# Routing of a mixture-of-experts layer in batches of three token tiles, with token lists made by one-hot products instead of scattered DMAs

## The chip, the cores and the metric

The kernel runs on one core of one Trainium2 chip. The metric is device time in microseconds (us) of one execution. The five engines are named as the profile names them: PE is TensorE (PEld its weight loads), DVE is VectorE, ACT is ScalarE, POOL is GpSimd, SP is SyncE, which here only issues DMAs.

## What is computed

One layer of a decoder for 1024 prompt tokens and 8 single-token samples. What matters here is the second sub-layer and the router in it (cut from the reference):

```
x = x + gt1 * rms_norm(y, g_post_mix)
h2 = rms_norm(x, g_pre_ffn) * (1 + sc2) + sh2
grp_logits = h2 @ w_router_grp + b_router_grp            # 4 groups
p_g = softmax(grp_logits)[argmax];  g_idx = argmax(grp_logits)
exp_logits = h2 @ w_router_exp + b_router_exp            # 32 experts, 8 per group
top_v, top_i = top_k(exp_logits of group g_idx, 2)
top_w = softmax(top_v) * p_g
f = sum over the 2 experts of top_w * (silu(h2 @ w_gate) * (h2 @ w_up)) @ w_down
x = x + gt2 * rms_norm(f, g_post_ffn)
```

## The kernel before

Tokens are cut in NQ = 9 tiles: tile 0 holds the 8 sample rows, tiles 1 to 8 hold 128 prompt rows each. D_MODEL is 1024, so a row has KD = 8 pieces of 128. The program has four stages one after another: the input projection of v, the f stage (all other input projections, mixing and pooling), the w stage (output projection, residual, h2, routing), and the expert stage (32 experts, one after another), followed by an end stage that weighs and adds the two expert rows of each token. The change lies in the w stage, with one edit that reaches the expert stage. Each engine has its own program, written by hand, and engines wait for each other by semaphores; an engine never overtakes its own order.

**The w stage.** It is written as steps q of a software pipeline (`w_step` on each engine). In step q:

- PE multiplies tile q by `w_out` in two halves of 24 matmuls (`y_half`, L1941); between the halves it turns h2 of tile q-2 (`h2_turn`, 8 transposes, L1951) and makes the places of tile q-3 (`places`, L1962 and L1964: how many earlier tokens chose the same expert). After the second half it makes the logits of tile q-2 (`logits`, L1972).
- DVE first routes tile q-3 (`route_of`, L1557 to L1582, a chain of small operations in which nearly each waits for the one before), then makes the residual x2 of tile q-1 (`residual`, L1521 and L1525), the low part of the next tile's split for the f32 product (`m_low`, L1504), the weights of tile q-3 (`weights_of`, L1589 to L1596), h2 of tile q-1 (`modulate`, L1536 and L1539) and the list slots of tile q-3 (`slots_of`, L1603 to L1620).
- ACT makes the square sums of y and x2 (`y_square` L1113, `x2_square` L1122), the high part of the split (`m_high`, L1107), the copy of the turned h2 out of PSUM (`h2_turned`, L1129) and the exponentials of the router (`exps`).
- POOL makes the reciprocal roots (L807, L809) for the residual and for h2, and then scatters the token numbers of tile q-3 into `token_lists` in device memory, with two indirect DMAs (`scatter`, L874).
- SP loads the tile of the merged activations two tiles ahead (`load_m`, L654), stores h2 (`store_h2`, L663, it waits for `modulate`) and loads x (`load_x`, L648), in this order, and puts the weights of the first experts in between.

After the last tile POOL waits for all scatters, reads the lists back (`lst`, L901), copies the two columns of an expert (`idx`, L908) and gathers the expert's rows of h2 with an indirect DMA (L913).

**The rows of h2.** The router and expert weights are loaded with the channel order d = p*8 + k (partition p, piece k). For the 8 pieces of a transpose to be contiguous, `modulate` writes h2 in the turned order: its inputs are read with a step of 8 elements (`turned`, L1507). So h2, its copy in device memory and the gathered rows all stand in turned order.

**The expert stage.** For each expert PE makes gate and up (`gate_up`, L2012, 16 matmuls that the profile counts as 32), turns the next expert's gathered rows (`turn_in`, L2005, 8 transposes), and makes the down product of the expert before (`down`, L2021).

Steps 4 to 7 of the w stage are a loop (`run_steps`) on every engine, the others are written out.

## Time and profile before

| | us |
|---|---|
| median of 3 runs | 988.62 (988.6 to 989.27) |
| span of the profiled execution | 987.7 |
| w stage, first product of tile 1 to last product of tile 8 | 561.2 to 676.7 |
| from there to the first expert's transposes | 676.7 to 726.0 |
| expert stage on PE, to its last matmul | 726.0 to 929.3 |
| end stage | 929.3 to 987.7 |

The profile is one execution on the chip. The views used below are: the page's busy times; the windows, which give the busy time of each engine and the granted clock of PE in a stretch; the chain of waits, which follows the work that ended last back from instruction to instruction; the timeline, which lists instructions by start; and the groups by line and shape. The profiled span is 0.9 us under the median of the runs.

### The profile page before, as it was taken

The page shows a single profiled execution, that of the slowest core. Times are in us where ns is not written, and L with a number is a line of the kernel's source. Part 1 is how long each engine was busy: PE and PEld are TensorE (multiplying, and loading weights), DVE is VectorE, ACT ScalarE, POOL GpSimd, SP SyncE. Part 2 cuts the span into 40 slices and gives each one's busy share as a digit, 9 for nine tenths or more (in the row PEclk, how much of TensorE's full clock was granted, in tenths as well). Part 3 has the DMA queues.
Part 4 walks back from the last instruction along what each step waited for, and adds up shares of the span by engine and source line. Part 5 has one row for each costly group of instructions (what it writes and reads, how often), then busy time and mean ns, then how long its engine had stood idle before and what let it go on. Part 6 is the DMA issues. An engine that isn't in the chain of part 4 may idle for free. (4 is left out here: it accounts for less than half of the span.)

```text
span 987.7 us, 14037 instructions
## 1 busy us (share of the span) xinstructions
PE 860.5 (87%) x5215; PEld 747.0 (76%) x5215; DVE 443.0 (45%) x740; ACT 267.7 (27%) x360; POOL 174.0 (18%) x264
## 2 busy tenths in 40 slices
PE   7889999999999999999998799895359999999500
PEld 3368889998999999999998487784358888888400
DVE  0367785564252442514423667787601111111175
ACT  2343322313133121322212324232012222222252
POOL 1023330000000000000000211212323333333132
PEclk9999999999999999999999899997569999999855
DMA  9901226506615154251522644423569899982184
GB/s 319 318 3 65 85 78 197 175 2 181 187 53 151 61 157 140 66 164 46 149 81 111 199 169 153 128 72 142 213 240 329 335 333 345 349 305 74 58 316 181
DMA packets 111743, 166.17 MB, mean 168 GB/s; under 512 B 12504, under 2 KB 84280, under 8 KB 110648
## 3 DMA queue, kind: packets, MB, share of 16 engines
q1 hardware_dynamic: 96471, 138.64, 42.1%
q0 software_dynamic: 11264, 21.58, 5.9%
q10 hardware_dynamic: 3960, 5.33, 1.7%
q8 instruction: 28, 0.46, 0.2%
q14 instruction: 20, 0.16, 0.1%
HBM read 147.97 MB, written 34.42 MB: 185 GB/s over the span
## 5 line engine op out<-in xcount | busy, mean ns | idle before, releaser
L1818 PE MATMUL PS<-hT_hi,w_hi 128*128 128x344 f32 x672 | 146.7, 326 | 0.0
L1818 PE MATMUL PS<-hT_lo,w_hi 128*128 128x344 f32 x672 | 142.7, 320 | 0.0
L1818 PE MATMUL PS<-hT_hi,w_lo 128*128 128x344 f32 x672 | 141.6, 319 | 0.0
L2012 PEld LDWEIGHTS PS<-hgT,wgu 128*128 128x128 f32 x1024 | 120.6, 194 | 16.6 <-issue 13.9
L2012 PE MATMUL PS<-hgT,wgu 128*128 128x128 f32 x1024 | 121.1, 277 | 1.6 <-DVE hgT L1673 1.6
L1818 PEld LDWEIGHTS PS<-hT_hi,w_hi 128*128 128x128 f32 x672 | 112.3, 188 | 3.4 <-issue 3.4
L1818 PEld LDWEIGHTS PS<-hT_lo,w_hi 128*128 128x128 f32 x672 | 113.6, 189 | 0.0
L1818 PEld LDWEIGHTS PS<-hT_hi,w_lo 128*128 128x128 f32 x672 | 111.9, 188 | 0.0
L1673 DVE COPY hgT<-PS 128x512 f32<-128x512 f32 x32 | 22.1, 692 | 169.8 <-PE PS L2005 169.8
L1347 DVE TENSOR_TENSOR w_lo<-wraw,w_hi 128x1024 fp32r<-128x1024 f32 x28 | 34.2, 1222 | 85.5 <-ACT w_hi L1032 85.4
L1941 PE MATMUL PS<-wo_hi,mt_hi 128*128 128x512 f32 (+1 forms) x144 | 59.7, 415 | 8.7 <-DVE mt_lo L1504 8.7
L2021 PE MATMUL PS<-wd,actT 128*128 128x512 f32 x128 | 60.3, 593 | 1.2 <-ACT ysb L1199 1.2
L1776 PE MATMUL PS<-wv_hi,ht_hi 128*128 128x512 f32 (+1 forms) x144 | 57.3, 398 | 1.4 <-DVE ht_lo L1305 1.4
L1941 PE MATMUL PS<-wo_lo,mt_hi 128*128 128x512 f32 (+1 forms) x144 | 57.8, 402 | 0.0
L1941 PE MATMUL PS<-wo_hi,mt_lo 128*128 128x512 f32 (+1 forms) x144 | 57.8, 401 | 0.0
L1776 PE MATMUL PS<-wv_lo,ht_hi 128*128 128x512 f32 (+1 forms) x144 | 56.4, 392 | 0.0
L1776 PE MATMUL PS<-wv_hi,ht_lo 128*128 128x512 f32 (+1 forms) x144 | 56.4, 392 | 0.0
L807 POOL TENSOR_SCALAR ms<-ss 128x1 f32<-128x1 f32 (+1 forms) x36 | 18.5, 514 | 205.1 <-ACT xn L977 99.6
L1191 ACT ACTIVATE hgT<-PS 128x512 f32<-128x512 f32 x32 | 19.1, 597 | 125.8 <-PE PS L2005 125.8
L920 POOL DMA_INDIRECT expert_outs<-ysb,idx x32 | 32.2, 1006 | 112.3 <-DMA expert_outs<-ysb,idx 60.6
L2005 PE MATMUL PS<-ident,hg 128*128 128x128 f32 x256 | 34.1, 277 | 14.1 <-DMA hg<-h,idx 14.1
L853 POOL DMA_DIRECT2D merged<-mg x8 | 4.5, 560 | 231.7 <-DVE mg L1495 231.7
(221 smaller groups left out, 1287.4 us busy)
## 6 DMA issues: line engine op xcount, KB each, us to landing
ada_raw<-in_w_ada_dram SPq DMA_DIRECT2D x16, 1024.0 KB, 7.4
wgu<-in_w_exp_gate_dram SPq DMA_DIRECT2D x32, 512.0 KB, 5.0
wgu<-in_w_exp_up_dram SPq DMA_DIRECT2D x32, 512.0 KB, 10.1
wd<-in_w_exp_down_dram SPq DMA_DIRECT2D x32, 512.0 KB, 10.6
wraw<-in_w_in_dram SPq DMA_DIRECT2D x28, 512.0 KB, 7.9
adaV<-in_w_ada_dram SPq DMA_DIRECT2D x8, 1024.0 KB, 12.4
yg<-expert_outs SPq DMA_DIRECT2D x8, 1024.0 KB, 6.5
merged<-mg POOLq DMA_DIRECT2D x8, 516.0 KB, 3.0
```

The lines of the kernel that those rows point to most:

```text
L807: pool.tensor_scalar(tmp, src, scale, EPS, ALU.mult, ALU.add).then_inc(tmp_made, 1)
L853: pool.dma_start(merged_dram[bass.ds(q, 1)].rearrange("a p t -> p (a t)"), mg[:, par, :]).then_inc(mg_out[par], 16)
L920: pool.indirect_dma_start(out_dram, bass.IndirectOffsetOnAxis(idx[s % IX][:, 1:2], 0), ysb[:, s % 2, :], None, bounds_check=2 * TOK - 1, o ...
L1191: act.activation(hgT[par][:, 4:8, :].rearrange("p k n -> p (k n)"), PS[:, 1, :], ACT.Copy).then_inc(hgT_b, 1)
L1347: dve.tensor_tensor(w_lo[hslot][:, :, :], wraw[:, slot], w_hi[hslot][:, :, :].bitcast(F32), ALU.subtract).then_inc(w_lo_made, 1)
L1673: dve.tensor_copy(hgT[par][:, 0:4, :].rearrange("p k n -> p (k n)"), PS[:, 0, :]).then_inc(hgT_a, 1)
L1776: mm = pe.matmul(PS[0:rows, 2 + 2 * par + half, :], a[par][:, k, 0:rows], b[:, k, cols], start=(k == 0 and j == 0), stop=(k == KD - 1 and ...
L1818: mm = pe.matmul(PS[:, REGION[region] + t, 0:THIRD], a[hslot][:, k, :], b[:, k, t * THIRD:(t + 1) * THIRD], start=(k == 0 and j == 0), sto ...
L1941: mm = pe.matmul(PS[0:r, 2 * par + half, :], a[par][:, k, 0:r], b[:, k, half * 512:(half + 1) * 512], start=(n == 0), stop=(n == 3 * KD - 1))
L2005: mm = pe.transpose(banks(0, 2)[:, k * P:(k + 1) * P], hg[par][:, k * P:(k + 1) * P], ident[:, :])
L2012: mm = pe.matmul(PS[:, bank, j * P:(j + 1) * P], wgu_[:, j, k, :], hgt[:, k, :], start=(k == 0), stop=(k == KD - 1))
L2021: mm = pe.matmul(PS[:, 5 + half, :], actT[:, par, :], wd[slot][:, half * 512:(half + 1) * 512], start=True, stop=True)
```

## The change

- The routing (`route_of`, `slots_of`, `weights_of`, `exps`, `places`) handles three tiles at once: tiles 0 to 2, 3 to 5 and 6 to 8. The logits of three tiles stand side by side in one PSUM bank. DVE routes in steps 5, 8 and 11, and makes slots in steps 7 and 10 and once after the steps. Routing now comes after `modulate` in its step instead of ahead of `residual`. Tile 0 is padded to 128 rows, with its unused rows masked.
- h2 is kept in plain order: `modulate` reads and writes contiguous rows. The transposes on PE (`h2_turn`, `turn_in`) read their stationary operand with a step of 8 elements (`every`).
- The scatters of POOL in the steps are gone, and so are the wait for them and the read of the lists. Instead DVE makes one-hot rows of the places (`oh_pos`, 128x768 in bf16) and products of the choice with the token number (`rowid`), PE multiplies them (`lists`, 6 matmuls for three tiles, added up over all tiles in PSUM bank 7), and `lists_of` on DVE turns the sums into `lst`. The scatters remain only in the branch for experts with more than 128 tokens.
- The steps of the w stage are written out on PE, DVE and ACT; on POOL and SP the loop stays.
- Three semaphores of the f stage become one (`gated`), and POOL makes some more constants at the start.

The diff, cut to its core:

```
+        BATCH = [tuple(range(i, i + NB)) for i in range(0, NQ, NB)]
+        ROUTE_STEP = [b[-1] + 3 for b in BATCH]
+        SLOT_STEP = [ROUTE_STEP[0] + 2, ROUTE_STEP[1] + 2]
+        EXP_STEP = [ROUTE_STEP[0] + 1, ROUTE_STEP[1] + 1, ROUTE_STEP[2]]
...
             def w_step(q, par, half, looped):          # POOL
                 if looped or 1 <= q <= NQ:
                     y_root(q - 1, 1 - par, looped or q > 1)
                     x2_root(q - 1, 1 - par, looped or q > 1)
-                if looped or q >= 3:
-                    scatter(q - 3, 1 - par, looped or q > 3)
...
-            pool.wait_ge(scat[0], 32 * 5)
-            pool.wait_ge(scat[1], 32 * 4 + SCAT_IN[1])
-            pool.dma_start(lst[:, :, :].rearrange("p n o -> p (n o)"), LISTS[0:P, :]).then_inc(lst_in, 16)
-            pool.wait_ge(lst_in, 16)
+            pool.wait_ge(list_made, 4)
...
-                    a2, b2 = turned(A2b[:, :]), turned(B2b[:, :])
-                out = straight(h2[0:r, par, :])
+                    a2, b2 = A2b[:, :], B2b[:, :]
+                out = h2[0:r, par, :]
...
-                dve.scalar_tensor_tensor(out, turned(x2_at(q, r)), rs2[0:r, 2 + par:3 + par], a2,
+                dve.scalar_tensor_tensor(out, x2_at(q, r), rs2[0:r, 2 + par:3 + par], a2,
...
+            def lists_of():
+                dve.wait_ge(list_mm, len(BATCH))
+                dve.tensor_reduce(val[:, :], PS[:, 7, 0:2 * NE].rearrange("p (a e) -> p e a", e=NE), AX_X, ALU.add
...
             def w_step(q, par, half, looped):          # DVE
-                if looped or q >= 3:
-                    route_of(q - 3, looped or q > 3)
-                if looped or 1 <= q <= NQ:
-                    residual(q - 1, 1 - par, half - (1 - par), looped or q > 1)
-                if not looped and q > NQ:
-                    slots_of(q - 3, 1 - par, half + par - 2, True)
-                if looped or q + 1 < NQ:
-                    m_low(q + 1, 1 - par, looped or True)
-                if looped or q >= 3:
-                    weights_of(q - 3, looped or q > 3)
-                if looped or 1 <= q <= NQ:
-                    modulate(q - 1, 1 - par, looped or q > 1)
-                if looped or 3 <= q <= NQ:
-                    slots_of(q - 3, 1 - par, half + par - 2, looped or q > 3)
+                if q in SLOT_STEP:
+                    slots_of(SLOT_STEP.index(q))
+                if 1 <= q <= NQ:
+                    residual(q - 1, 1 - par, half - (1 - par), q > 1)
+                if q in ROUTE_STEP:
+                    logits_of(ROUTE_STEP.index(q))
+                if q + 1 < NQ:
+                    m_low(q + 1, 1 - par, True)
+                if 1 <= q <= NQ:
+                    modulate(q - 1, 1 - par, q > 1)
+                if q in ROUTE_STEP:
+                    route_of(ROUTE_STEP.index(q))
+                if q in SLOT_STEP:
+                    weights_of(SLOT_STEP.index(q))
...
+            def every(ap, k):
+                return ap.rearrange("q (p k) -> q k p", k=KD)[:, k, :]
...
-                    mm = pe.transpose(banks(4, 2)[:, k * r:(k + 1) * r], h2[0:r, par, k * P:(k + 1) * P],
-                                      ident[0:r, 0:r])
+                    mm = pe.transpose(banks(4, 2)[:, k * r:(k + 1) * r], every(h2[0:r, par, :], k), ident[0:r, 0:r])
...
+            def lists(b):
+                pe.wait_ge(oh_made, b + 1)
+                for j, q in enumerate(BATCH[b]):
+                    for k in range(2):
+                        mm = pe.matmul(PS[:, 7, 0:2 * NE], oh_pos[:, j * 2 + k, :],
+                                       rowid[:, j, k, :, :].rearrange("p a e -> p (a e)"),
+                                       start=(q == 0 and k == 0), stop=(q == NQ - 1 and k == 1))
+                mm.then_inc(list_mm, 1)
...
+                if q + 1 in SLOT_STEP:                 # PE
+                    places(SLOT_STEP.index(q + 1))
+                if q in SLOT_STEP:
+                    lists(SLOT_STEP.index(q))
...
-                    mm = pe.transpose(banks(0, 2)[:, k * P:(k + 1) * P], hg[par][:, k * P:(k + 1) * P], ident[:, :])
+                    mm = pe.transpose(banks(0, 2)[:, k * P:(k + 1) * P], every(hg[par][:, :], k), ident[:, :])
```

What this does to the order on two engines. On DVE, before, from the residual to the slots in one step (x and xw: residual; e, pg, rw, wts: weights; h2buf: `modulate`; mp, mrun, tidu: slots):

```order
465 L1521 SCALAR_TENSOR_TENSOR x_193<-PS,rs_120,G1b 128x1024
466 L1525 TENSOR_TENSOR x_193<-x_193,xw 128x1024
467 L1589 TENSOR_SCALAR e_95<-e_93 128x1
468 L1590 RECIPROCAL pg<-se 128x1
469 L1592 RECIPROCAL rw<-e_95 128x1
470 L1594 TENSOR_TENSOR wts<-rw,pg 128x1
471 L1596 TENSOR_TENSOR wts<-wts,e_93 128x1
472 L1536 SCALAR_TENSOR_TENSOR h2buf<-x_193,rs_120,A2b 128x1024
473 L1539 TENSOR_TENSOR h2buf<-h2buf,B2b 128x1024
474 L1603 TENSOR_TENSOR mp<-PS,m_86 128x64
475 L1606 TENSOR_TENSOR mrun<-mrun,mb 128x32
```

On DVE, now, around the last tile (mb to rowid: the end of routing tiles 3 to 5; then residual and `modulate` of tile 8; then their slots):

```order
346 L1610 TENSOR_TENSOR mb<-m_202 128x96
347 L1611 TENSOR_TENSOR dm<-etop 128x3
348 L1612 CAST gid<-gix 128x3
349 L1613 CAST ei<-eix 128x6
350 L1614 TENSOR_TENSOR rowid<-m_202,in_tile 128x6x32
351 L1616 TENSOR_TENSOR rowid<-m_202,of_tile 128x6x32
352 L1536 SCALAR_TENSOR_TENSOR x_182<-PS,rs_109,G1b 128x1024
353 L1540 TENSOR_TENSOR x_182<-x_182,xw 128x1024
354 L1551 SCALAR_TENSOR_TENSOR h2buf<-x_182,rs_109,A2b 128x1024
355 L1554 TENSOR_TENSOR h2buf<-h2buf,B2b 128x1024
356 L1624 TENSOR_TENSOR m_202<-PS,m_202 128x192
```

Nothing of the routing stands between the last residual and the last h2 any more; the small operations of three tiles stand in one block, three times as wide.

On PE, before, what follows the last product of tile 8 (L1972: logits, L1951: transposes of h2, L1962 and L1964: places, L1996: the count):

```order
1290 L1972 MATMUL PS<-wr,h2T 128x40 x8
1291 L1951 MATMUL PS<-ident,h2buf 128x128 x8
1292 L1962 MATMUL PS<-mb,upper 128x32
1293 L1964 MATMUL PS<-mrun,ones 128x32
1294 L1972 MATMUL PS<-wr,h2T 128x40 x8
1295 L1951 MATMUL PS<-ident,h2buf 128x128 x8
1296 L1962 MATMUL PS<-mb,upper 128x32
1297 L1964 MATMUL PS<-mrun,ones 128x32
1298 L1972 MATMUL PS<-wr,h2T 128x40 x8
1299 L1962 MATMUL PS<-mb,upper 128x32
```

On PE, now, from the last logits to the first expert's transposes (L2001: transposes of h2, L2038: logits, L2012 to L2017: places, L2025: lists, L2066: the count, L2075: transposes of gathered rows):

```order
1392 L2001 MATMUL PS<-ident,h2buf 128x128 x8
1393 L2038 MATMUL PS<-wr,h2T 128x40 x8
1394 L2025 MATMUL PS<-rowid,oh_pos 128x64 x6
1395 L2012 MATMUL PS<-mb,upper 128x32
1396 L2017 MATMUL PS<-mrun,ones 128x32
...
1402 L2014 MATMUL PS<-mb,ones 128x32 x2
1403 L2017 MATMUL PS<-mrun,ones 128x32
...
1405 L2075 MATMUL PS<-ident,hg_220 128x128 x8
```

The last logits no longer stand behind a places product that waits for a routing on DVE; the places of the last three tiles and the lists come after them.

## Rows read from the trace of the kernel before

**Rows 1.** The page, part 1: busy us, share of the span and instructions per engine.
```profile
PE 860.5 (87%) x5215; PEld 747.0 (76%) x5215; DVE 443.0 (45%) x740; ACT 267.7 (27%) x360; POOL 174.0 (18%) x264
```

**Rows 2.** Windows: stretch, its us, busy us (count) per engine, PEclk, DMA share, GB/s.
```profile
680.00:700.00 20.00, 7.22 (x34) 6.16 (x34) 14.38 (x61) 4.05 (x10) 6.91 (x10) 0.51 0.39 139
```

**Rows 3.** Chain of waits, one step of the w stage: start us, us, what.
```profile
646.07 2.07 DVE h2buf L1536
...
651.62 5.11 DMA mt<-merged
...
658.49 1.20 DVE mt_lo L1504
...
660.78 0.16 DVE wts L1596
660.94 2.07 DVE h2buf L1536
```

**Rows 4.** Timeline of PE: start us, us, engine, line, operation, count, [idle before, releaser].
```profile
600.31 2.07 PE L1972 MATMUL PS<-wr,h2T 128*128 128x40 f32 x16 [1.69 <-ACT h2T L1129]
...
646.76 1.87 PE L1972 MATMUL PS<-wr,h2T 128*128 128x40 f32 x16
654.02 1.04 PE L1951 MATMUL PS<-ident,h2buf 128*128 128x128 f32 x8
655.88 0.19 PE L1962 MATMUL PS<-mb,upper 128*128 128x32 bf16 x1 [0.82 <-DVE mb L1581]
661.51 1.87 PE L1972 MATMUL PS<-wr,h2T 128*128 128x40 f32 x16
```

**Rows 5.** Timeline of all engines where tile 8's product ends.
```profile
676.34 0.39 PE L1941 MATMUL PS<-wo_hi,mt_lo 128*128 128x512 f32 x1
...
676.85 1.02 ACT L1113 ACTIVATE x<-PS 128x1024 f32<-128x1024 f32 x1 [1.25 <-PE PS L1941]
...
681.91 1.05 POOL L874 DMA_INDIRECT token_lists<-tidu,lrow  x1 [6.20 <-DVE lrow L1616]
```

**Rows 6.** The same, from tile 8's root to the first expert's transposes.
```profile
684.30 0.23 POOL L807 TENSOR_SCALAR ms<-ss 128x1 f32<-128x1 f32 x1
...
685.27 1.28 DVE L1521 SCALAR_TENSOR_TENSOR x<-PS,rs,G1b 128x1024 f32<-128x1024 f32 x1
...
692.30 2.03 DVE L1539 TENSOR_TENSOR h2buf<-h2buf,B2b 128x1024 f32<-128x1024 f32 x1
...
703.28 3.61 PE L1972 MATMUL PS<-wr,h2T 128*128 128x40 f32 x16
...
706.92 0.20 DVE L1557 TENSOR_TENSOR lg<-PS,biasr 128x40 f32<-128x40 f32 x1 [0.62 <-PE PS L1972]
...
710.70 0.19 DVE L1581 TENSOR_TENSOR mb<-m 128x32 bf16<-128x32 f32 x1
...
719.68 0.18 POOL L908 COPY idx<-lst 128x2 uint32<-128x2 uint32 x1 [1.59 <-DMA lst<-token_lists]
...
725.98 1.97 PE L2005 MATMUL PS<-ident,hg 128*128 128x128 f32 x8 [14.08 <-DMA hg<-h,idx]
```

**Rows 7.** Groups by shape, DVE, w stage: line, tiles, shapes, count | busy us, mean ns | idle.
```profile
L1539 DVE TENSOR_TENSOR h2buf<-h2buf,B2b 128x1024 f32<-128x1024 f32 x8 | 17.0, 2123 | 0.3
...
L1525 DVE TENSOR_TENSOR x<-x,xw 128x1024 f32<-128x1024 f32 x4 | 4.9, 1225 | 0.1
```

**Rows 8.** Groups by shape, PEld, 745 to 900 us, columns as in rows 7.
```profile
L2012 PEld LDWEIGHTS PS<-hgT,wgu 128*128 128x128 f32 x805 | 93.9, 192 | 12.0 <-issue 11.5 <-DVE actT L1682 0.5
L2005 PEld LDWEIGHTS PS<-ident,hg 128*128 128x128 f32 x205 | 23.3, 141 | 0.0
```

**Rows 9.** Chain of waits, one expert: start us, us, what.
```profile
742.09 3.57 PE PS L2012 x32
745.66 0.87 PE PS L2005 x8
746.53 1.72 PE PS L2021 x4
```

More of the change, by code:

```diff
@@ L867, in x2_root @@
                 root(q + NQ, ss2[0:r, c], ms2[0:r, c], 1.0 / D, sum2_made, sum2_mean, rs2[0:r, c], sum2_root)
-            def scatter(q, par, looped):
-                r = rows_of(q, looped)
-                wait_apart(pool, slot_made, q + 1, pool_passed)
-                for k in range(2):
-                    pool.indirect_dma_start(list_dram, bass.IndirectOffsetOnAxis(lrow[par][k][0:r, :], 0),
-                                            tidu[0:r, par, k, :], None).then_inc(scat[par], 16)
             def w_step(q, par, half, looped):
@@ L890, in _ @@
                 pool.memset(t[:, :], 0.0).then_inc(hg_zero, 1)
-            for q in range(NQ + 1, NQ + 3):
-                w_step(q, q % 2, q // 2, False)
             pool.wait_ge(hg_zero, HG)
@@ L940, in _ @@
             with pool.If(fullest > P):
+                for q in range(NQ):
+                    r = rows_of(q, False)
+                    for k in range(2):
+                        pool.indirect_dma_start(list_dram, bass.IndirectOffsetOnAxis(lrow[0:r, q, k:k + 1], 0),
+                                                tidu[0:r, q, k, :], None).then_inc(o_list, 16)
                 with pool.Fori(1, NQ) as c:
@@ L1078, in f_step @@
                 act.wait_ge(blk_mm, q * 3 + (NG + 2))
-                wait(act, m2_made, q)
+                wait(act, gated, q * 3)
                 act.wait_ge(spare_read, q + 1)
@@ L1177, in w_step @@
                     h2_turned(q - 2, par, looped or q > 2)
-            run_steps(act, w_step, 0, NQ + 3, 4, 8)
+                if q in EXP_STEP:
+                    exps(EXP_STEP.index(q))
+            for q in range(NQ + 3):
+                w_step(q, q % 2, q // 2, False)
             act.wait_ge(lg_mm, NQ)
@@ L1660, in _ @@
             dve.wait_ge(rows_made, 4)
-            run_steps(dve, w_step, 1, NQ + 3, 4, 8)
+            dve.wait_ge(consts, 4)
+            dve.memset(lg[:, 0, :], 0.0).then_inc(route, 1)
+            done_route += 1
+            dve.wait_ge(route, done_route)
+            for q in range(1, NQ + 3):
+                w_step(q, q % 2, q // 2, False)
+            slots_of(len(BATCH) - 1)
+            lists_of()
+            weights_of(len(BATCH) - 1)
             dve.wait_ge(cnt_mm, 1)
-            dve.tensor_reduce(most[:, :], PS[:, 7, 0:NE], AX_X, ALU.max).then_inc(cnt_made, 1)
+            dve.tensor_reduce(most[:, :], PS[:, 6, CNT_AT:CNT_AT + NE], AX_X, ALU.max).then_inc(cnt_made, 1)
             dve.wait_ge(cnt_made, 1)
@@ L1967, in logits, with places @@
-            def logits(q, par, looped):
-                r = rows_of(q, looped)
+            def places(b):
+                pe.wait_ge(m_made, b + 1)
+                wait(pe, mrun_made, b)
+                wait(pe, mp_made, b)
+                for j, q in enumerate(BATCH[b]):
+                    at = POS_AT + j * NE
+                    last = j == 0 and b == 0
+                    mm = pe.matmul(PS[:, 6, at:at + NE], upper[:, :], mb[:, q, :], start=True, stop=last)
+                    for i in range(j):
+                        mm = pe.matmul(PS[:, 6, at:at + NE], ones[:, :], mb[:, BATCH[b][i], :], start=False,
+                                       stop=(b == 0 and i == j - 1))
+                    if b > 0:
+                        mm = pe.matmul(PS[:, 6, at:at + NE], ones[:, :], mrun[:, :], start=False, stop=True)
+                mm.then_inc(pos_mm, 1)
@@ L1969, in logits @@
                 pe.wait_ge(h2T_made, q + 1)
-                wait(pe, lg_made, q)
+                wait(pe, lg_made, b)
+                wait(pe, mp_made, sum(at <= q + 2 for at in SLOT_STEP))
                 for k in range(KD):
-                    mm = pe.matmul(PS[0:r, 6, 0:NL], h2T[:, par, k, 0:r], wr[:, k, :], start=(k == 0),
+                    mm = pe.matmul(PS[0:r, 6, at:at + NL], h2T[:, par, k, 0:r], wr[:, k, :], start=(k == 0),
                                    stop=(k == KD - 1))
```

353 lines of the change are left out of this document (192 added, 161 removed).

## The prediction, made before the changed kernel ran

> **What bounds the kernel now.** The page's busy times come first [rows 1]: PE is busy 87% of the span, so the change can earn only where PE is not. The windows say where that is: between 680 and 700 us PE works 7.2 of 20 us at a granted clock of 0.51 [rows 2], the lower of its two levels (1.2 GHz), which it took after PE had begun to wait. The timeline bounds the hole: tile 8's last product ends at 676.34 + 0.39 = 676.73 [rows 5], the first expert's transposes start at 725.98 [rows 6]. In these 49.3 us PE does little, and the change rewrites nearly all that the others do in them.
>
> Ahead of the hole the w stage takes 676.73 - 598.62 = 78.1 us for tiles 4 to 8 (598.62 is where the logits at 600.31 began to wait, 1.69 us earlier [rows 4]), 15.6 a tile. Two loops of nearly one length hold it. PE's own: one step is 661.51 - 646.76 = 14.75 us [rows 4], of which 0.82 is a wait for `mb` of DVE and about 0.1 the two places products; without both it would be 13.85. And a loop through SP, a DMA and ACT, in the chain of waits [rows 3]: `modulate` starts at 646.07, behind it SP issues the load of `mt` at 651.62, which takes 5.1, then `mt_lo` on DVE at 658.49, the last of the weights at 660.78, and the next `modulate` at 660.94: 14.87 us. Behind the hole PE bounds: an expert costs 3.57 + 0.87 + 1.72 = 6.16 us with no idle time [rows 9].
>
> **The change part by part.**
>
> (a) `modulate` contiguous. Now its second operation takes 2.12 us and the same operation on contiguous f32 rows of the same shape 1.22 [rows 7]; the first is as long (2.07 in [rows 3]). Two per tile: 4.2 becomes 2.5, 1.7 less, on the SP loop in every step and once on the path in the hole.
>
> (b) Routing in batches and after `modulate`. The SP loop loses (a) and most of the way from `mt_lo` to `modulate` (660.94 - 658.49 - 1.20 = 1.25, weights and waits), and ends near 12: what is late next is PE. PE's wait for `mb` goes from all steps; places come once before tile 8 ends (6 small products after tile 6), `lists` once (6 more): at 0.1 us for two, as above, 0.3 each, 0.6 together. Five tiles then take 5 x 13.85 + 0.6 = 69.9 us against 78.1: **8.2 us saved**. In them go the loop's branch on DVE, the 1.69 us wait at 600.31 and the slow clock after it. DVE has the room: in its fullest step residual 2.5, `mt_lo` 1.2, `modulate` 2.5 and a routing of some 6.7 make 12.9, under 13.85, and the wait for the routing (places) stands a whole step later on PE. Bounds: 4 (one wait stays per step) and 9.5.
>
> (c) The hole. I count from E, the end of tile 8's product. Before: E = 676.73, and `idx` is copied at 719.68 [rows 6]: 43.0 us. After:
> - Root. The square on ACT starts 0.1 after E [rows 5] and takes 1.2 with its readout. Before, POOL then stood in the scatter at 681.91 [rows 5], which waits for DVE's `lrow`, and began the root only at 684.30 [rows 6]. Without scatters it follows at once: 684.30 to 685.27 is 0.97 for the root, so the residual can start at E + 2.5. DVE's routing of tiles 3 to 5, ahead of it, is over at about the same time.
> - The residual starts at 685.27 and h2's second operation at 692.30 [rows 6]: 7.03, of which 2.1 is h2's first operation, now 1.2. With the second one at 1.2, h2 is ready 7.35 after the residual starts: E + 9.9 (before E + 17.6).
> - PE and ACT until the last logits. ACT copies tile 7's turned h2 behind the square of tile 8 (at about E + 6.5, 1.0), then tile 7's logits at the low clock, 3.6 [rows 6], places of tiles 3 to 5 (9 small products, 0.8), transposes of tile 8 (2.0, the low-clock figure [rows 6]), copy 1.0, logits 3.6: E + 18.9. DVE's slots of tiles 3 to 5 and POOL's fills of `hg` lie beside this.
> - Routing tiles 6 to 8. For one tile 706.92 to 710.70 + 0.19 = 3.97 [rows 6]. An operation costs about 1.04 ns per element beyond its start (1.22 us for 1024, 0.19 for 32 [rows 6, 7]). Three tiles add eight small repeats (max and index search) at about 0.1 to 0.15 and some 500 elements: 1.5. `mb` at E + 24.5.
> - Places (0.9) beside the `rowid` products; slots: 192 elements 0.35, a sum of 192 0.4, the one-hot compare of 768 elements 0.95, with waits 1.9; `lists` 0.8 beside sums on DVE that last 1.5; then four small dependent steps of `lists_of` 1.3; `idx` copied: E + 29.9.
>
> So 43.0 becomes 29.9: **13.1 us saved**. None of the new operations has a row of its own; if each is half as long again as the nearest row says (11 us of work), it is 7.5, if all waits between them shrink too, 15.
>
> (d) Gather after `idx`: unchanged, 725.98 - 719.68 = 6.3. The weights of experts 3 to 5 are issued behind the last h2, 20 us ahead of it instead of 25, and are in by then.
>
> (e) Costs hidden. The extra constants on POOL lie at the start, where POOL waits for x. Joining three semaphores moves no wait. The written-out steps of the w stage need more instructions than the loop; no row shows a wait for them at the other written-out steps, so I put it at nothing (bound: 1 us).
>
> (f) **Strided transposes.** `every` makes PE load its stationary operand with a step of 32 bytes: 8 loads a turn, 7 turns ahead of E (two more in the hole, at the low clock and beside waits), 31 in the expert stage, where a turn costs 0.87 [rows 9], 109 ns per transpose, with nothing of PE idle. No row shows a strided load on PE. What speaks for cheap: a load of 128 columns shows as 141 ns in a turn and as 192 in `gate_up` [rows 8], and that longer one still keeps a pace of 3.57/32 = 112 ns [rows 9]. So a strided load may be some 50 ns longer and cost nothing. What speaks against: on DVE the step of 8 takes 2123 ns against 1225 [rows 7], 0.88 ns more per element and 2.07 in all. At 2.07 ns per element a load of 128 takes 265 ns, 156 over the pace, 1.25 us a turn. Ends of the range: nothing, and 38 x 1.25 = 47 us. I take nothing: DVE's ratio (1.7 times) on the part of the load that grows with columns (192 - 141 = 51 ns is what doubling the per-column time does) still stays within 192. The price between, a load at half the rate of the slower loads (2 x 107 = 214 ns), is 0.85 a turn, 32 us.
>
> The Trainium skill (Advanced Engine Details and Errata, Memory Cachelines) says that SBUF is read in lines of 16 bytes, and that at least two accesses must fall on one line to hide its latency. A step of 32 bytes gives one. On DVE the trace agrees, with 2.12 against 1.22. By that rule taken over to PE one to one the sum would end in rival 1, by the loads' spare time in the forecast.
>
> **The sum.** 987.7 - 8.2 - 13.1 = 966.4 for the profiled execution, and with the 0.9 by which the median stands above it **967**. The range of this case is 961 to 973.
>
> **The rivals.**
>
> 1. *The strided loads set PE's pace.* Place: the 31 turns in the expert stage, then the 7 before. It decides from 21.3/38 = 0.56 us a turn, that is from a load of 109 + 70 = 179 ns: above it the kernel is slower than before. At 214 ns 967 + 32 = 999; at DVE's 265 ns 967 + 47 = 1014. For: the DVE rows, and no idle time behind the turns. Against: the 51 ns of room. Chance 0.17 for about 999 (985 to 1005) and 0.09 for about 1014.
>
> 2. *The hole shrinks by half only.* The chain of wide operations is slower than its parts, or POOL's four fills of `hg`, which now start right after h2's first operation, hold DVE's casts, so that slots and weights of tiles 3 to 5 push the last logits. Then (c) gives 5 to 7 instead of 13, and (b) 5: 976 (973 to 984). For: no row shows operations of this width. Against: the last logits leave DVE 6 us of room. Chance 0.12.
>
> 3. *The step stays at 14.8.* The SP loop is not shortened, as `mt`'s load waits for something else than h2's store; then (b) gives 2 and (c) 13: 973. It lies at the edge of the forecast's range. Chance 0.05.
>
> **How the numbers follow.** Forecast 0.57, rival 1 0.26, rival 2 0.12, rival 3 0.05. The low end is 961. On the high side the range goes over rivals 2 and 3 and the 999 case to 1003; left out are the 1014 case and some edges, about 0.17. A measurement of this kernel can tell 0.2% (2 us) from no change. Faster by more: forecast, rivals 2 and 3 and a little of rival 1 below 986.6: 0.74. Within 0.2%: 0.02. Slower: 0.24. The likeliest case's own range is 961 to 973.
>
> **What the profile after would show.** (a) Both operations of `modulate` near 1.25 us. (b) Steps on PE 13.9 us apart from tile 4 on, places in one of them only, no idle time ahead of them. (c) POOL's root within 1 us of the square's end; h2 of tile 8 ready 10 us after its product; `idx` copied 30 us after it, with DVE's work from logits to `lst` about 11 us. (f) The turn in the chain of waits: 0.87 us as before; 1.7 would be the 214 ns case, 2.1 DVE's pace, and an expert 7.0 or 7.4 instead of 6.16. The prediction is wrong if a turn costs over 1.4 us, or if DVE's last routing takes twice the 5.5 us.

## The result, and the profile after

The changed kernel takes **959.46 us** (median of 4 runs, 958.21 to 962.58), the kernel before, run beside it, 988.94 (988.6 to 989.84). The ratio is 0.9705, with a 95% interval of 0.9687 to 0.9722: 29.5 us less. The forecast was 967, from 961 to 1003. The direction was right and the saving was larger than the range allowed for: the time lies 1.5 us below its low end.

The page of the changed kernel, the span, the busy times, and the slices of PE's clock:

```profile
span 960.9 us, 13628 instructions
...
PE 859.2 (89%) x5240; PEld 749.0 (78%) x5240; DVE 410.5 (43%) x582; ACT 267.5 (28%) x354; POOL 153.8 (16%) x258
...
PEclk9999999999999999999999999999589999999855
```

PE's busy time has not moved (860.5 before, [rows 1]), and the span has lost 26.8 us. So what was won is time in which PE was idle. The clock dips in the slices from 673 to 721 us, where the hole is, and again in the end stage.

**The w stage.** The chain of waits, tiles 3 to 8 (start us, us, what):

```profile
597.08 1.71 PE PS L2038 x16
...
610.71 1.71 PE PS L2038 x16
...
653.45 0.17 PE PS L2025 x6
...
660.07 5.49 PE PS L1987 x24
```

Nothing but PE is left in it (left out are its products between the logits and turns shown). One step is 610.71 - 597.08 = 13.63 us. Tile 8's product ends at E = 660.07 + 5.49 = 665.56, so tiles 4 to 8 take 665.56 - 597.08 = 68.5 us against 78.1 before ([rows 4, 5]), and `lists` costs 0.17.

**The hole.** The chain of waits from E on:

```profile
667.90 1.29 DVE x L1536
...
672.68 3.63 PE PS L2038 x16
...
676.55 1.80 PE PS L2001 x8
...
683.13 0.29 DVE lg L1572
683.45 0.32 DVE gtop L1581 x3
...
683.95 0.43 DVE gix L1585 x3
...
686.84 0.26 DVE mb L1610
...
691.63 0.19 POOL idx L922
```

The root follows the square at once, and the residual starts at E + 2.3. `idx` is copied at 691.63, E + 26.1 (before E + 43.0). The two operations of `modulate` stand in the timeline of DVE:

```profile
672.76 1.28 DVE L1551 SCALAR_TENSOR_TENSOR h2buf<-x,rs,A2b 128x1024 f32<-128x1024 f32 x1 [2.32 <-POOL rs L839]
674.08 1.23 DVE L1554 TENSOR_TENSOR h2buf<-h2buf,B2b 128x1024 f32<-128x1024 f32 x1
```

They took 2.07 and 2.12 us [rows 3, 7]. `h2` is ready at 675.31, E + 9.75. The turn behind it starts only at 676.55, because PE was still at tile 7's logits (672.68 to 676.31) and the places.

**The expert stage**, chain of waits, the first experts:

```profile
697.26 1.99 PE PS L2075 x8
...
700.05 6.66 PE PS L2082 x32
...
712.21 0.88 PE PS L2075 x8
...
714.82 3.57 PE PS L2082 x32
```

The first turn comes 5.6 us after `idx` (before 6.3). The first gate_up takes 6.66 us, where it took 5.24 before: the granted clock in the stretch around it (700 to 706.8 us, before 728 to 734) was 0.56 now and 0.69 before, so PE was at its low clock for longer. From then on an expert costs 3.57 + 0.89 + 1.72 = 6.18 us, 0.02 more than in [rows 9]. The loads, groups by shape from 735 to 870 us, show what the step of 32 bytes costs (line, tiles, shapes, count, busy us, mean ns):

```profile
L2082 PEld LDWEIGHTS PS<-hgT,wgu 128*128 128x128 f32 x697 | 81.4, 192 | 10.5 <-issue 10.1 <-DVE actT L1728 0.5
L2075 PEld LDWEIGHTS PS<-ident,hg 128*128 128x128 f32 x176 | 21.4, 191 | 0.0
```

A strided load takes 191 ns instead of 141 [rows 8], which is what every load of gate_up takes, and PE's pace hardly shows it.

**Where the 26.8 us of the profiled executions are.** Tile 3 ends 1.5 earlier (598.62 to 597.08). Tiles 4 to 8 give 9.6, E to `idx` gives 16.9, and from `idx` to the last product of the experts it is 210.9 instead of 209.6, 1.3 back. The end stage is 58.4 us in both. That makes 26.7. The 1.5 can't be told from the spread between runs: in a later run with the same code up to there, tile 3's logits start at 593.00 (experiment 3), 4 us earlier than here. But it need not be nothing either: this mark lies at 593.0 to 597.5 in the changed kernel and its eight variants, and at 596.6 to 599.0 in the kernel before and its four. The changed kernel's profiled execution was its slowest (962.58), which is why the medians are 29.5 apart.

### The profile page after: what moved, and what is told of

It is laid out like the page before. It is cut to its first block and busy times, and to the rows that moved or that the text cites. A ratio compares the mean times of both kernels' runs of the same rounds, so it can differ in the third digit from the quotient of the medians.

```text
span 960.9 us, 13628 instructions
## 1 busy us (share of the span) xinstructions
PE 859.2 (89%) x5240; PEld 749.0 (78%) x5240; DVE 410.5 (43%) x582; ACT 267.5 (28%) x354; POOL 153.8 (16%) x258
## 5 line engine op out<-in xcount | busy, mean ns | idle before, releaser
L1368 DVE TENSOR_TENSOR w_lo<-wraw,w_hi 128x1024 fp32r<-128x1024 f32 x28 | 34.2, 1222 | 84.7 <-ACT w_hi L1052 84.7
L837 POOL TENSOR_SCALAR ms<-ss 128x1 f32<-128x1 f32 (+1 forms) x36 | 11.7, 326 | 242.6 <-ACT xn L997 96.2
L1220 ACT ACTIVATE ysb<-PS 128x1024 f32<-128x1024 f32 x32 | 32.8, 1025 | 32.9 <-PE PS L2091 32.9
## 6 DMA issues: line engine op xcount, KB each, us to landing
adaV<-in_w_ada_dram SPq DMA_DIRECT2D x8, 1024.0 KB, 11.1
```

The lines of the kernel that those rows point to most:

```text
L1220: act.activation(ysb[:, par, :], banks(5, 2), ACT.Copy).then_inc(ysb_made, 1)
L1368: dve.tensor_tensor(w_lo[hslot][:, :, :], wraw[:, slot], w_hi[hslot][:, :, :].bitcast(F32), ALU.subtract).then_inc(w_lo_made, 1)
```

## The experiments

Times are set against the kernel before on the same chip, which took 989.5, 988.7 and 988.4 us in the three groups of runs. E is always the end of tile 8's product. "Tiles 4 to 8" runs from the end of tile 3's product to E.

**1. The rows: undone alone, and done alone.** The changed kernel with `modulate` turned again and contiguous transposes:

```diff
-                out = h2[0:r, par, :]
+                out = straight(h2[0:r, par, :])
...
-                dve.scalar_tensor_tensor(out, x2_at(q, r), rs2[0:r, 2 + par:3 + par], a2,
+                dve.scalar_tensor_tensor(out, turned(x2_at(q, r)), rs2[0:r, 2 + par:3 + par], a2,
...
-                return ap.rearrange("q (p k) -> q k p", k=KD)[:, k, :]
+                return ap.rearrange("q (k p) -> q k p", k=KD)[:, k, :]
```

> The changed kernel with one part undone: modulate writes h2 with the turned order again (both of its operations strided on VectorE), and the transposes read contiguous columns. Batches, order and lists on chip stay. Theory (the saving is PE setting the pace of the w stage, and a shorter serial chain behind tile 8; strided loads are free): modulate's two operations are 2.1 us each again instead of 1.2, which is 1.7 us once, in the chain behind tile 8's product; in the steps before it the loop over mt's load has 1 to 2 us to spare, so the step stays near 13.6; the turns get 0.02 us shorter each, 0.7 in all. Time 959.5 + 1.7 - 0.7 = 960.5, at most 962. Rival A (contiguous modulate is what made the steps shorter): 1.7 us in each of five steps too, 967 to 969. Rival B (the strided loads do cost, hidden in other differences): 957 or less.

Measured: **962.17**, ratio 0.9718 (0.9693 to 0.9743), at the edge of the theory and far from rival A. The interval overlaps that of the changed kernel, so the time alone does not show the part's price; the trace does, below. The kernel before with the same part done alone (the diff the other way round, on the old functions):

> The kernel before with this part of the change alone: modulate contiguous, transposes read with a step of 32 bytes. Theory: 1.8 us less in the chain behind tile 8's product, and at most 0.5 a step ahead of it, since PE's own step of 14.75 us with its wait for mb is nearly as long as the loop over mt's load; 0.7 more for 38 turns. 989 - 1.8 - (0 to 2.5) + 0.7: 985.5 to 988. Rival A (contiguous modulate carries the w stage): 1.7 less in each step, 980 or less. Rival B (strided loads cost): not faster than 989.

Measured: **976.07**, ratio 0.9863 (0.9838 to 0.9888), 13.5 us less, where my theory gave 1 to 3.5. The rival was the nearer one. Its chain of waits in the w stage:

```profile
626.22 1.71 PE PS L1976 x16
...
639.97 1.71 PE PS L1976 x16
```

A step is 639.97 - 626.22 = 13.75 us with one routing in every step, and PE waits for next to nothing. Tiles 4 to 8 take 68.7 us against 78.1, and E to `idx` is 38.2 against 43.0. So contiguous rows alone buy nearly the whole gain of the w stage (9.4 of 9.6 us). And the other run shows that the batches without them buy nearly as much: tiles 4 to 8 take 70.0 us there, and E to `idx` 29.0 against 26.1 in the changed kernel. The loop that sets the pace is then the one over `mt`'s load:

```profile
608.40 2.11 DVE h2buf L1557
...
614.07 4.84 DMA mt<-merged
...
622.15 2.11 DVE h2buf L1557
```

622.15 - 608.40 = 13.75, over PE's own 13.63, and the five steps average 14.0. The two parts overlap: 13.5 alone, 27.4 for the rest alone, together 29.5 and not 41.

**2. What was the loop of the kernel before?** Three edits of it tell. First GpSimd's scatter of tile 5 behind tile 8's roots:

```diff
+                if not looped and q == NQ:
+                    scatter(q - 4, par, True)
-                if looped or q >= 3:
+                if looped or q >= 3 and q != NQ - 1:
                     scatter(q - 3, 1 - par, looped or q > 3)
```

> The kernel before with one thing moved: the scatter of tile 5 stands on GpSimd's queue behind the roots of tile 8 instead of ahead of them. Theory (the root of tile 8 stood 2.4 us behind the scatter's wait for lrow): the residual starts about 2 us earlier and idx is made as much earlier, 986.5 to 987. Rival (VectorE, with slots and weights of its own, is late anyway): the residual starts when VectorE is free, 988.5 to 989.5.

Measured: **989.66**, ratio 1.0001 (0.9988 to 1.0014). The residual still starts 8.5 us after E. Moving the scatter gained nothing, since VectorE was late itself, and its chain of waits shows the queue that it had to get through:

```profile
643.92 2.08 DVE h2buf L1538
...
648.10 0.26 DVE mp L1605
...
649.71 0.21 DVE lg L1559
...
653.78 1.29 DVE x L1523
...
658.81 2.08 DVE h2buf L1538
```

This is a second loop of 658.81 - 643.92 = 14.89 us, on VectorE alone but for the square and root: `modulate` 4.2, slots 1.6, routing 4.1, residual 2.6, and 2.4 until the root and the weights are done. The kernel before runs through the same loop ahead of tile 8. It is as long as the loop over `mt`'s load [rows 3], and the turned rows are in both. That is why 1.7 us less in `modulate` puts both under PE's 13.75.

Second, the order alone: one routing per step still, but behind `modulate` (and, not shown, `places` at the end of PE's step and `exps` last on ScalarE).

```diff
                     modulate(q - 1, 1 - par, looped or q > 1)
                 if looped or 3 <= q <= NQ:
+                    route_of(q - 3, looped or q > 3)
+                    weights_of(q - 3, looped or q > 3)
                     slots_of(q - 3, 1 - par, half + par - 2, looped or q > 3)
```

> The kernel before with the order alone changed, up to tile 8: routing of one tile still in every step, but on VectorE behind modulate, the places products on PE at the step's end, the Exp of ScalarE last. Behind tile 8's product all as before. Theory (the wait for mb and the routing ahead of modulate made the steps long): steps of 13.7 to 14.2 us instead of 14.8 to 15.6, so 4 to 8 us less: 981 to 985. Rival (only batches make room on VectorE, or the loop over mt's load waits for something else): steps as before, 988 to 990.

Measured: **1022.57**, ratio 1.0329 (1.0305 to 1.0353), 33 us slower. Neither theory had that. The chain of waits of one step:

```profile
598.84 2.07 DVE h2buf L1538
...
608.72 0.23 DVE lrow L1618 x2
...
611.30 0.86 POOL token_lists L874
...
612.50 0.58 POOL rs L809
```

The slots now end far behind `modulate`, GpSimd's two scatters wait for them, and the roots of the next tile stand behind the scatters: a serial loop through three engines, about 20 us a step. Third, the same order with the scatter a step later:

```diff
-                if looped or q >= 3:
-                    scatter(q - 3, 1 - par, looped or q > 3)
+                if looped or 4 <= q <= NQ:
+                    scatter(q - 4, par, looped or q > 4)
```

> The kernel before with the order alone changed, as in the run that took 1022.6, and GpSimd's scatter of a tile's lists one step later, behind the roots of the next tile. In that run a step took 20.3 us: modulate, routing, slots, two scatters of GpSimd, and only behind them the roots of the next tile. Theory: without the scatter in that loop a step is bound by PE again, 13.75 us, or by the loop over mt's load with the strided modulate, up to 14.2; five steps of it are 7 to 9 us less than before, 980 to 983. Rival (VectorE's queue is the longer loop, scatter or not): steps above 15, 990 or more.

Measured: **1000.39**, ratio 1.012 (1.0096 to 1.0145). The scatter was two thirds of the harm (22 of 33 us), but the order still loses: the time and the steps (17.8 us on average) are those of the rival, though its cause, VectorE's queue alone, is not what the trace shows. Tiles 4 to 8 take 89.1 us. In PE's timeline the gaps ahead of a tile's products are 11.1, 4.3 and 4.2 us in three of the five steps, where 1.7 is what the logits need, and the half behind such a gap takes 7.0 to 8.4 us instead of 5.7. The chain of waits goes there from VectorE's routing through `places` to the logits (3.56 us, the low clock) and to the next product. Which of these links decides I did not separate. The order by itself is not what helps.

**3. The order in the changed kernel.** Routing of a batch back ahead of `mt_lo` and `modulate`:

```diff
                     logits_of(ROUTE_STEP.index(q))
+                    route_of(ROUTE_STEP.index(q))
                 if q + 1 < NQ:
                     m_low(q + 1, 1 - par, True)
```

> The changed kernel with the routing of a batch back ahead of mt_lo and modulate on VectorE. Theory: in the two steps that have a routing (4.5 us with its rowid products) modulate comes that much later, and with it h2, the load of mt and mt_lo; the loop over the load has 1.5 to 2 us to spare, so PE waits 2 to 3 us in each: 963 to 966. Rival (VectorE's work has room enough wherever it stands): 959 to 960.

Measured: **959.19**, ratio 0.9707 (0.9687 to 0.9727): no difference, the rival was right. Its chain of waits:

```profile
593.00 1.71 PE PS L2037 x16
...
655.99 5.49 PE PS L1986 x24
```

Tiles 4 to 8 take 655.99 + 5.49 - 593.00 = 68.5 us, the same as in the changed kernel. With contiguous rows and a routing in one step of three, VectorE has so much room that it does not matter where the routing stands.

**4. The lists.** The changed kernel with its batches, but the lists scattered to DRAM by GpSimd and loaded back:

```diff
-            pool.wait_ge(list_made, 4)
+            scatter(1)
+            scatter(2)
+            pool.wait_ge(scat, 32 * NQ)
+            pool.dma_start(lst[:, :, :].rearrange("p n o -> p (n o)"), LISTS[0:P, :]).then_inc(lst_in, 16)
+            pool.wait_ge(lst_in, 16)
```

> The changed kernel with one part undone: the token lists go through DRAM again, by two indirect DMAs of GpSimd for each tile and one load back at the end; batches of three, plain rows and the order stay. No one-hot products, no rowid. Theory (the lists on chip are what makes the last batch cheap): from lrow, at about 25 us behind tile 8's product, six scatters of 1 us each on GpSimd, 2.1 for the last to land, 2.0 for the load back: idx at 35 to 36 us behind the product instead of 26, less 1 us for the operations left out: 967 to 969. Rival (the gain behind tile 8 is from batches and order alone): 960 to 963.

Measured: **972.12**, ratio 0.9829 (0.9805 to 0.9852). The chain of waits behind the last routing:

```profile
689.52 0.18 DVE lrow L1644
689.97 0.95 POOL token_lists L911
...
696.28 2.13 DMA token_lists<-tidu,lrow
...
699.03 2.00 DMA lst<-token_lists
701.08 0.19 POOL idx L940
```

From `lrow` to `idx` it is 11.6 us. In the changed kernel it is 1.9 (`lrow` at 689.73), beside 1 us for the one-hot compare ahead of it. E to `idx` is 701.08 - 665.7 = 35.4 us, as expected, against 26.1. Some 0.7 of that is the root of tile 8, which stood behind the first batch's scatters (2.1 behind E, not 1.4); the rest of the 9.3 us hangs on the lists on chip. But it is the price of scatters in batches, six in a row: in the kernel before, with two behind the last routing, `lrow` to `idx` is 7.3 us (712.37 to 719.68), not 11.6. The time came out 3 to 5 us above the expectation. By the profiled spans the two kernels are 9.7 us apart and by their medians 12.7, so the spread between executions can account for it.

**5. The clock in the hole.** In the changed kernel PE was busy for 4.16 of the 10 us from 680 on, and the granted clock was at its lower level. The windows view (stretch, its us, busy us and count of PE, PEld, DVE, ACT, POOL, then PEclk, DMA share, GB/s):

```profile
680.00:690.00 10.00, 4.16 (x36) 3.89 (x35) 6.39 (x38) 1.04 (x7) 0.00 (x0) 0.50 0.97 390
```

I added products that nobody reads, in each gap of PE:

```diff
+            def fill(n):
+                for _ in range(n):
+                    pe.matmul(PS[:, 2, 0:P], ident[:, :], ident[:, :], start=True, stop=True)
...
+                if q >= NQ:
+                    pe.wait_ge(y_scaled, NQ - 1)
+                    fill(52 if q == NQ else 8)
...
+            fill(34)
             places(len(BATCH) - 1)
+            fill(18)
             lists(len(BATCH) - 1)
...
+            fill(55)
             turn_in(0, 0, 0)
+            fill(5)
```

> The changed kernel with products added that nobody reads: ident times ident, 128 columns, into a bank of PSUM that is free at this point, 52 of them between tile 8's product and the logits of tile 7, and 8, 34, 18, 55 and 5 in the later gaps until the first expert's gate_up. In the changed kernel the turn of tile 8 takes 1.95 us, the last logits 3.64, the first expert's turn 1.99 and its gate_up 6.66, against 0.89, 1.71, 0.89 and 3.57 at the high clock, and tile 7's logits 3.63. Theory (these lengths are the clock, which falls to its lower level when PE waits): all five at their high-clock lengths; 1.1 + 1.9 + 1.1 + 3.1 on the path, 1.1 more from tile 7's logits, which delay tile 8's turn: 8 us less, 951 to 953. Rival A (they are long for another reason, such as fresh weights or transfers beside them): lengths as before, and the added products only delay: 960 to 963. Rival B (the clock stays high, but the added products stand in the way of real ones): 4 us less, 955 to 957.

Measured: **968.27**, ratio 0.9787 (0.976 to 0.9814), 9 us slower than the changed kernel. Its chain of waits:

```profile
665.66 11.61 PE PS L2047 x104
...
708.42 0.88 PE PS L2087 x8
...
710.42 3.57 PE PS L2094 x32
```

The clock part held: the last gate_up in the fence is the first expert's, at 3.57 instead of 6.66, its turn 0.88 instead of 1.99, and the logits 1.71 instead of 3.63. The fill part did not: each product of `ident` with itself is two instructions (x104 for 52), 223 ns and not 109, and the fills ran past their gaps. That is rival B's mechanism, at a larger price than it gave. Two more runs: one with the copy of tile 7's turned `h2` ahead of tile 8's square on ScalarE,

```diff
+                if q == NQ:
+                    h2_turned(q - 2, par, True)
                 if looped or 1 <= q <= NQ:
                     x2_square(q - 1, 1 - par, half - (1 - par), looped or q > 1)
-                if looped or 2 <= q <= NQ:
+                if 2 <= q < NQ:
```

> The changed kernel with one swap on ScalarE's queue behind tile 8's product: the copy of tile 7's turned h2 stands ahead of the square of x2 of tile 8. In the changed kernel tile 8's turn starts 1.1 us behind its h2, since tile 7's logits and the places products stand ahead of it on PE. Theory: tile 7's logits are done before h2 of tile 8 is ready, the turn starts with it, 1.1 us less: 958.4, and idx 25.0 us behind the product instead of 26.1. Rival (the copy delays the square, and with it h2): idx no earlier, 959.5 or a little more.

measured **958.76**, ratio 0.9681 (0.9649 to 0.9714). In its trace E is 665.79 and `idx` 690.83, so E + 25.0, as the theory had it. The time can't tell 1.1 us. The other with this swap and the same fills (10, 42, 8, 34, 18, 55, 5):

> Both edits at once: the swap on ScalarE and PE kept busy with products that nobody reads. Theory: with logits at the high clock the swap has little left to give, 951 to 952.5. Rival: the products added ahead of tile 8's turn (42) run into it, and nothing is gained over the kernel with added products alone, or a us lost.

measured **970.74**, ratio 0.9814 (0.9791 to 0.9838); its theory rested on the same wrong 109 ns, and its rival came out: nothing gained over the added products alone. With the fills cut to fit (6, 22, 4, 17, 9, 31, 3):

> The swap on ScalarE with PE kept busy again, but with half as long a fill: each added product of ident with itself took 223 ns (two instructions of 112 each) where 109 had been counted on, so the earlier fills ran past the waits they should fill. Now 6, 22, 4, 17, 9, 31 and 3 products. In the kernels with added products the turn of tile 8 took 0.97, the last logits 1.71, the first expert's turn 0.88 and its gate_up 3.57. Theory: with the fills no longer in the way, these lengths stay and idx comes about 21 to 22 us behind tile 8's product instead of 26.1; the first gate_up is 3.1 us shorter; 8 us less than the changed kernel: 951 to 953. Rival (fills of this length let the clock fall, or still delay): 956 or more.

Measured: **954.42**, ratio 0.9658 (0.963 to 0.9685), about 5 us less than the changed kernel by the two ratios, and the fastest version of this study. It holds the swap too: against the swap alone (0.9681) the intervals overlap, and it is the marks in the traces that show what the fills add. Its windows and its chain of waits:

```profile
680.00:690.00 10.00, 9.29 (x92) 8.79 (x91) 7.44 (x40) 1.04 (x7) 1.57 (x3) 1.00 0.99 391
```

```profile
674.77 0.91 PE PS L2003 x8
...
676.78 1.99 PE PS L2040 x16
...
687.27 0.20 POOL idx L922
...
688.48 5.22 DMA hg<-h,idx
...
695.73 3.81 PE PS L2096 x32
```

E is 663.8 here. `idx` comes at E + 23.5, where the swap alone had 25.0 and the theory 21 to 22: the fill ahead of tile 8's turn still ran 1.2 us past `h2` (ready at 673.6), and behind the last logits the work is on VectorE, where the routing takes the same 3.97 us (678.79 to 682.76) at either clock. From the first turn to the end of the experts it is 3.7 us less (201.6 against 205.2), and the gather took 5.2 instead of 4.4. So 2.6 + 3.7 - 0.9 = 5.4 of the 8 expected.

**6. The step of the loads.** The changed kernel with 24 more transposes per expert:

```diff
+                    flat = wgu[s][:, :, :, :].rearrange("p j k n -> p (j k n)")
+                    for k in range(KD):
+                        pe.transpose(banks(0, 2)[:, k * P:(k + 1) * P], flat[:, k * P:(k + 1) * P], ident[:, :])
+                    for k in range(KD):
+                        pe.transpose(banks(0, 2)[:, k * P:(k + 1) * P], every(flat[:, 0:D], k), ident[:, :])
+                    for k in range(KD):
+                        pe.transpose(banks(0, 2)[:, k * P:(k + 1) * P],
+                                     flat.rearrange("q (p k) -> q k p", k=2 * KD)[:, k, :], ident[:, :])
```

> The changed kernel with 24 transposes more for each expert, ahead of its gate_up, on tiles of weights, their results never read: 8 with contiguous columns, 8 with a step of 32 bytes, 8 with a step of 64 bytes. Theory (a step costs TensorE's load nothing that shows): 0.87 to 0.90 us for each set of eight, 85 us more in all, 1045. Rival (a step of more than one line costs more, as on VectorE where 32 bytes cost 1.7 times): the set with 64 bytes at 1.3 us or more, 1056 or later.

Measured: **1046.34** (one run). The chain of waits, the three sets ahead of one expert:

```profile
772.64 0.87 PE PS L2104 x8
773.52 0.89 PE PS L2106 x8
774.41 0.91 PE PS L2108 x8
```

Contiguous 0.87, a step of 32 bytes 0.89, of 64 bytes 0.91; their loads take 140, 191 and 195 ns in the groups. The theory held.

## Why the prediction was right and where it was wrong

(a) **Contiguous modulate**: right as a size (1.28 and 1.23 us for the 1.22 foreseen), wrong as a role. It was priced as a help to the loop over `mt`'s load. Alone, it takes the whole waiting out of the w stage (experiment 1), because it shortens that loop and the equally long one on VectorE (experiment 2).

(b) **w stage**: 8.2 forecast, 9.6 measured, just past its upper bound of 9.5. The mis-sized terms are PE's own step, 13.63 instead of 13.85 (5 x 0.2), and places with `lists`, where a bf16 product of 32 or 64 columns costs about 0.03 us and not the 0.05 that "0.1 us for two" gave (0.32 for the twelve, not 0.6). In the step, the wait for `mb` and the places were taken as 0.82 + 0.1; in the timelines of PE the product behind the turn starts 1.92 us after the turn before (654.02 to 655.94) and 0.81 now (617.81 to 618.62), so they cost 1.1. "Routing behind modulate" as a cause fell: batches have room anywhere (experiment 3), and single routings behind `modulate` cost 33 us (experiment 2). The prediction named one loop where there were two of 14.9 us. That its size came so near with the causes weighed like this is in part luck: either of the two parts alone gives most of it.

(c) **The hole**: 13.1 forecast, 16.9 measured, outside the 7.5 to 15 given. This is the step that failed: its chain was right, and its terms for work that no row showed (the wide routing, places, slots and lists) were mis-sized, all too dear. With these 3.8 us the forecast would have been 963, and its low end, kept 6 us below it, 957. Along its own marks, in us after E, with the value before worked out from [rows 5, 6]:

| | before | forecast | after |
|---|---|---|---|
| residual starts | 8.5 | 2.5 | 2.3 |
| `h2` of tile 8 ready | 17.6 | 9.9 | 9.75 |
| last logits done | 30.2 | 18.9 | 17.5 |
| `mb` | 34.2 | 24.5 | 21.5 |
| `idx` copied | 43.0 | 29.9 | 26.1 |

The chain and its first half were right. Three terms were too dear. Places, nine products in 0.24 (676.31 to 676.55) and not 0.8, with an earlier copy and a turn of 1.80, made 1.4. The routing of three tiles was put at 5.5 us and took 687.10 - 683.13 = 3.97, exactly the time of one tile before. The two further tiles add 0.14 to `gtop` (0.32, against 0.18 for one tile in the chain of experiment 2's kernels) and 0.27 to `gix` (0.43 against 0.16): most of a small operation is its start and the wait for the one ahead of it, which three tiles share. And the copies `gid` and `ei` and the difference `dm`, which stood in that chain, stand behind `mb` now, which the prediction did not count. Slots and lists took 4.5 instead of 5.4. The 15 us for "if all waits between them shrink too" had the right idea and too small a size. Its reading that the scatter ahead of the root cost 2.4 us was wrong as a cause: without it the residual starts no earlier (experiment 2). It was VectorE's queue of `modulate`, slots and routing. Both went in the change, so that the sum did not suffer was luck.

What the hole's 16.9 us are made of, in us, with one part of the change added after another:

| | E to `lrow` | `lrow` to `idx` | E to `idx` |
|---|---|---|---|
| before | 35.6 | 7.3 | 43.0 |
| plain rows (experiment 1) | 31.1 | 7.1 | 38.2 |
| batches too, lists scattered (experiment 4) | 23.8 | 11.6 | 35.4 |
| lists on chip too (the change) | 24.2 | 1.9 | 26.1 |

How much is the batches' and how much the lists' depends on the order of the rows: batches make the scatters dearer (six in a row, 4.5 more), and the lists take that back together with the 5.2 that two scatters, the wait and the load had cost. Single routings with lists on chip were not run.

And some 3.1 of the 7.3 us by which batches shorten the way to `lrow` are a cost of the kernel before that the prediction did not see. The timeline of the kernel before, GpSimd's clearing of the four buffers `hg` (3.65 us for the four) and VectorE's routing of tile 7 beside it:

```profile
698.66 3.65 POOL L890 MEMSET hg<- 128x1024 f32 x4
...
699.02 3.32 DVE L1572 CAST ei<-eix 128x2 f32<-128x2 uint32 x1
```

The cast takes 0.17 us elsewhere. Here it ends at 702.34, 0.03 us after the clearing, and it stands in the chain of waits that leads to the last logits. The same is seen with plain rows alone (3.32 us, ending 0.02 after the clearing) and with the scatter moved (3.13, 0.02 after). In the changed kernel the clearing starts right behind the first operation of tile 8's `modulate` (674.18 to 677.81), no cast falls into it, and the operations beside it have their usual length. Rival 2 named this very meeting as a danger of the new order. It was a cost of the old one. With the scatters gone from GpSimd's queue the clearing comes earlier and misses the casts, which nobody had planned: that is luck. No run moved the clearing alone; the 3.1 is 3.32 less 0.17, read from the chain.

(d) **Gather**: 6.3 forecast, 5.6 measured. (e) **Hidden costs**: no row shows any. (f) **Strided transposes**: "may be some 50 ns longer and cost nothing" was 50 ns longer, 141 to 191, and 0.02 us a turn, 0.6 in the expert stage. Rival 1 needed 0.56 us a turn; the trace gives 0.02. The result was right, but not all of the working: the prediction let the kernel become slower from a load of 179 ns on, and 191 cost nothing that counts, so a load's length as the trace shows it is not what sets the turn's pace. That the step from 141 to 192 ns is a doubled time per column is shown by no row. What the forecast lacked here is the first gate_up, 6.66 for 5.24 at the low clock: with the 0.6, and less 0.7 for the gather, the 1.3 given back.

The Trainium skill (Advanced Engine Details and Errata, Memory Cachelines) states that at least two accesses must fall on one 16-byte line to hide SBUF's latency. VectorE agrees, with 2.12 against 1.23 us for `modulate`'s second operation. TensorE's loads show a cost as well, 191 for 141 ns, and no more at twice the step (195), but the time of the turn does not follow.

Rival 2 (the hole shrinks by half) and rival 3 (the step stays at 14.8) fell with `idx` at E + 26.1 and the step of 13.63. Of the 5.5 us by which the profiled span came out below the forecast's 966.4, 1.4 are (b), 3.8 are (c), 1.5 the earlier tile 3 that differs from run to run, less the 1.3 between `idx` and the experts' end. The median lies 7.8 below its 967.3, as it stood 0.9 above the profiled span before and stands 1.4 below it now; these 2.3 us are the choice of the execution that was profiled.

## What to carry to other kernels

Where two loops of the same length bind a stage, find what is in both: 1.7 us off a shared operation was worth 13.5 us, and the larger rewrite of the same stage added almost nothing there. Put small dependent operations of several tiles into one: three tiles cost the 4 us of one, while a move of single ones "out of the way" can close a new loop through another engine's queue (+33 us). Look for small operations that take many times their usual length: a cast of 0.17 us took 3.32 beside another engine's bulk work, and moving that work cost nothing. A turned access belongs where it is hidden: on TensorE's loads it costs 2% of a turn, on VectorE 70% of the operation.

## What the runs showed of the hardware that I had not expected

- PE kept busy through the hole holds the granted clock at 1.00 where it was 0.50, and what follows takes half the time: gate_up 3.57 or 3.81 for 6.66 us, logits 1.71 for 3.63. A shorter hole alone did not: the first gate_up behind it grew from 5.24 to 6.66 us.
- A small cast on VectorE (0.17 us) that met GpSimd's clearing of buffers took 3.1 to 3.3 us and ended 0.02 to 0.03 us behind it, in three kernels; in a fourth (the scatter a step later) it met the end of the clearing and took 1.67, ending 0.03 behind it.
- An f32 product of 128 x 128 by `matmul` is two instructions, 223 ns together at full clock; a `transpose` of the same shape is one, 109 to 112 ns.
- Two indirect DMAs of GpSimd for each tile, 1.0 us each to issue and 1.3 apart, are cheap beside a tile's step and dear in a batch: six in a row start over 6.3 us, and then come 2.1 for the last to land and 2.0 for the load back.
